# Gate and up products in Strassen's form for 20 of 22 row blocks, in a two-layer encoder step

**Profiler page.** How to read it: one execution, slowest core, us unless ns; L and a number is a source line. 1 busy time by engine, 2 the same in 40 slices (tenths; PEclk the granted TensorE clock), 3 DMA queues, 4 the chain that set the end, 5 groups by cost and what they waited for, 6 DMA issues and landing times.

```text
span 2998.3 us, 42431 instructions
## 1 busy us (share of the span) xinstructions
PE 2856.9 (95%) x16174; PEld 2454.1 (82%) x16174; DVE 1467.8 (49%) x2596; ACT 993.9 (33%) x1272; POOL 645.9 (22%) x280
## 2 busy tenths in 40 slices
PE   5999989999999999999999989899999999999997
PEld 2778733379999999999987976334999999999997
DVE  7757677785452534524544767763422122222124
ACT  4247746533221211111233565563332111121112
POOL 1411410011222231222242034000112212222221
PEclk9999989999999999999999999899999999999999
DMA  5412100242222222212241311002111111111112
GB/s 219 135 68 85 37 22 1 58 162 84 84 84 70 84 70 84 82 59 84 77 140 46 120 43 37 1 1 64 43 43 42 43 49 39 53 42 44 47 37 84
DMA packets 64439, 199.77 MB, mean 67 GB/s; under 512 B 16464, under 2 KB 16720, under 8 KB 63184
## 3 DMA queue, kind: packets, MB, share of 16 engines
q1 hardware_dynamic: 63280, 194.19, 19.4%
q10 hardware_dynamic: 1056, 4.19, 0.3%
HBM read 186.28 MB, written 11.54 MB: 66 GB/s over the span
## 4 chain that ended last, share of the span: by engine, by line
issue 43%; PE 31%; DVE 10%; ACT 7%; POOL 6%; DVEq 2%; DMA 1%; ACTq 0%; POOLq 0%; SPq 0%
PE ps L992 21%; POOL w_lo L619 5%; ACT notsel L781 5%; PE ps L1250 2%; PE ps L1234 1%; DVE smax L1738 1%; PE ps L1043 1%; DVE hf L1402 1%; DMA w_ada<-in_w_ada 1%; PE ps L1106 1%; PE ps L1218 1%; PE ps L1238 1%; DVE s_cand L1534 1%; PE ps L1240 1%; DVE s_keep L1546 1%
## 5 line engine op out<-in xcount | busy, mean ns | idle before, releaser
L619 POOL TENSOR_TENSOR w_lo<-w_raw,w_hi 128x1024 fp32r<-128x1024 f32 x202 | 497.5, 2463 | 1854.6 <-ACT w_hi L732 1854.6
L992 PE MATMUL ps<-u_hi,w_hi 128*128 128x352 f32 (+1 forms) x2112 | 457.5, 325 | 2.1 <-ACT rstd L936 2.1
L992 PE MATMUL ps<-u_hi,w_lo 128*128 128x352 f32 (+1 forms) x2112 | 458.4, 325 | 0.0
L992 PE MATMUL ps<-u_lo,w_hi 128*128 128x352 f32 (+1 forms) x2112 | 455.6, 324 | 0.0
L732 ACT CAST w_hi<-w_raw 128x1024 fp32r<-128x1024 f32 x202 | 211.1, 1045 | 535.8 <-PE ps L992 347.4
L992 PEld LDWEIGHTS ps<-u_hi,w_hi 128*128 128x128 f32 x2112 | 362.1, 189 | 3.7 <-ACT rstd L936 2.7
L992 PEld LDWEIGHTS ps<-u_lo,w_hi 128*128 128x128 f32 x2112 | 361.0, 189 | 0.0
L992 PEld LDWEIGHTS ps<-u_hi,w_lo 128*128 128x128 f32 x2112 | 360.9, 189 | 0.0
L781 ACT ACTIVATE notsel<-score,s_cand 128x384 bf16<-128x384 f32 (+3 forms) x248 | 297.6, 1202 | 139.1 <-DVE s_cand L1534 139.0
L1836 DVE SCALAR_TENSOR_TENSOR x<-ps,mod,x 128x704 f32 (+3 forms) x240 | 125.5, 579 | 368.3 <-PE ps L992 364.0
L992 PE MATMUL ps<-a_hi,w_hi 128*128 128x352 f32 x1056 | 228.7, 325 | 3.5 <-POOL w_lo L619 2.5
(11 more groups left out here) (270 smaller groups left out, 4014.9 us busy)
## 6 DMA issues: line engine op xcount, KB each, us to landing
w_raw<-in_w_up SPq DMA_DIRECT2D x88, 512.0 KB, 3.4
w_ada<-in_w_ada SPq DMA_DIRECT2D x48, 512.0 KB, 5.0
w_raw<-in_w_in SPq DMA_DIRECT2D x34, 512.0 KB, 3.5
cw<-in_convw SPq DMA_DIRECT2D x32, 512.0 KB, 5.3
ada_later<-in_w_ada SPq DMA_DIRECT2D x24, 512.0 KB, 3.7
w_raw<-in_w_down SPq DMA_DIRECT2D x32, 384.0 KB, 3.1
w_raw<-in_w_down SPq DMA_DIRECT2D x32, 320.0 KB, 2.9
w_raw<-in_w_out SPq DMA_DIRECT2D x16, 512.0 KB, 3.5
```

The costliest lines, as they stand in the source:

```text
L619: nc.gpsimd.tensor_tensor(w_lo[slot][:], w_raw[:], w_hi[slot][:].bitcast(F32), ALU.subtract)\
L992: last = nc.tensor.matmul(ps[:, bank + t, 0:w], wt[slot][:, kk, :], mv[:, kk, t * TW:t * TW + w], start=(at == 0 and p == 0), stop=(at == ...
```

**Timings so far.**

| quantity | before |
|---|---|
| median of three runs | 3000.76 us |
| the profiled execution | 2999.99 us, its span 2998.3 us |
| TensorE matmul busy | 2856.9 us (95%) |
| VectorE, ScalarE, GpSimd busy | 1467.8 us (49%), 993.9 us (33%), 645.9 us (22%) |
| granted TensorE clock, mean of the span | 0.984 |
| HBM traffic | 66 GB/s over the span |

**Reference program.**

```python
D_MODEL, SEQ, DEC_SEQ, DEPTH = 1024, 1024, 32, 2
D_FF = 2816                                   # 22 row blocks of 128
...
for l in range(DEPTH):
    mod = cond @ w_ada[l] + b_ada[l]          # 48 blocks of 128, six vectors
    sh1, sc1, ga1, sh2, sc2, ga2 = [m[:, None, :] for m in jnp.split(mod, N_MOD, axis=-1)]
    h = rmsnorm(x, g_norm1[l]) * (1.0 + sc1) + sh1
    z = h @ w_in[l]
    ...                                       # three mixers: gating, sparse attention, convolution
    x = x + ga1 * mix
    h2 = rmsnorm(x, g_norm2[l]) * (1.0 + sc2) + sh2
    x = x + ga2 * ((jax.nn.silu(h2 @ w_gate[l]) * (h2 @ w_up[l])) @ w_down[l])
```

**Patch.** The activations of the second norm are stored as `ub`: two halves of the features (4 blocks each) by two halves of the tokens (528 tokens each and four spare columns, 532 in all), hi and lo. Gate and up weights of one row block are treated as a 2x2 matrix of blocks (gate, up by feature half). For row blocks 2 to 21 seven products (Winograd's variant of Strassen's method) replace eight: each is 4 feature blocks x 3 (hi·hi, hi·lo, lo·hi) x 2 column tiles of 266. Sums of activations (`tf`, split into `tb`) are made once in a layer, sums of weights for each row block (GpSimd and VectorE), and VectorE and ScalarE add the products up. Row blocks 0 and 1 stay as plain products, in four column tiles of 266. Down products run after every second row block, for two rows at a time, with 352 columns as before. The feed-forward stages are now written out instead of looped. Of the `mod` strips, only 16 are computed in the first layer's feed-forward; in the second layer 24 more are computed beside its projections and attention and 8 beside its output projection, as the first layer did before.

```diff
-GROUPS = (6, 5, 6, 5)
+PLAIN = 2
+NM, NG = FF - PLAIN, FF // 2
+HALF = SEQ // 2 + DEC // 2 + 4
+HT = HALF // 2
...
+STAGES = [("M", 2), ("D", 0)] + [st for n in range(1, NG - 1) for st in (("M", 2 * n + 1), ("M", 2 * n + 2), ("D", n))] \
+    + [("M", FF - 1), ("D", NG - 1)]
...
+    def load_later(l, n0, n1):
...
-            if l == 0 and j in ADA_AT:
+            if j in ADA_AT:
                 n0 = sum(n for at, n in ADA_AT.items() if at < j)
-                modulate_later(n0, n0 + ADA_AT[j])
+                modulate_later(l, n0, n0 + ADA_AT[j])
             for n in range(*PAIRS_IN.get(j + 1, (0, 0))):
...
+        def entry_lo(sn, e):
+            n = ENTRY0[sn] + e
+            pool.wait_ge(e_hi_ready.sem, e_hi_ready.at(l, n + 1))
+            if STAGES[sn][0] == "M" and e in (E_S3, E_S4):
+                pool.wait_ge(dve_sum.sem, dve_sum.at(l, 2 * (STAGES[sn][1] - PLAIN) + 2))
+            if STAGES[sn][0] == "M" and e in (E_S1, E_S2, E_S3, E_S4):
+                src = e_sum[n % 4][:]
+            else:
+                src, which = raw_of(sn, e)
+            nc.gpsimd.tensor_tensor(e_lo[n % 4][:], src, e_hi[n % 4][:].bitcast(F32), ALU.subtract)\
+                .then_inc(e_ready.sem, 1)
...
+            entry_lo(sn, E_A11)
+            entry_lo(sn, E_A12)
+            m = i - PLAIN
+            n = ENTRY0[sn] + E_S2
+            slot_free(n)
+            for s in range(2):
+                pool.wait_ge(raw_loaded[s].sem, raw_loaded[s].at(l, (sn + 1) * DMA))
+            nc.gpsimd.tensor_tensor(e_sum[n % 4][:], raw_b[:, 0:4, :], w_raw[:, 0:4, :], ALU.subtract).then_inc(half_sum.sem, 1)
+            pool.wait_ge(half_sum.sem, half_sum.at(l, m + 1))
+            nc.gpsimd.tensor_tensor(e_sum[n % 4][:], e_sum[n % 4][:], raw_b[:, 4:8, :], ALU.add).then_inc(pool_sum.sem, 1)
+            entry_lo(sn, E_S2)
+            n = ENTRY0[sn] + E_S1
+            slot_free(n)
+            nc.gpsimd.tensor_tensor(e_sum[n % 4][:], raw_b[:, 0:4, :], raw_b[:, 4:8, :], ALU.add).then_inc(pool_sum.sem, 1)
+            for e in (E_S1, E_A22, E_S3, E_S4):
+                entry_lo(sn, e)
...
+        def entry_hi(sn, e):
+            n = ENTRY0[sn] + e
+            if n >= 4:
+                act.wait_ge(ff_done.sem, ff_done.at(l, ENTRY_USED[n - 4]))
+            else:
+                act.wait_ge(w_used.sem, w_used.at(l, FIRST_FF + 3 + n // 2))
+            kind, i = STAGES[sn]
+            if kind == "M" and e in (E_S2, E_S1):
+                act.wait_ge(pool_sum.sem, pool_sum.at(l, 2 * (i - PLAIN) + 1 + (e == E_S1)))
+                src = e_sum[n % 4][:]
+            elif kind == "M" and e in (E_S3, E_S4):
+                act.wait_ge(dve_sum.sem, dve_sum.at(l, 2 * (i - PLAIN) + 1 + (e == E_S4)))
+                src = e_sum[n % 4][:]
+            else:
+                src, which = raw_of(sn, e)
+                act.wait_ge(raw_loaded[which].sem, raw_loaded[which].at(l, (sn + 1) * DMA))
+            nc.scalar.copy(e_hi[n % 4][:], src).then_inc(e_hi_ready.sem, 1)
...
+        for sn, (kind, i) in enumerate(STAGES):
+            if kind == "M":
+                m = i - PLAIN
+                act.wait_ge(act_ready.sem, act_ready.at(l, 2 * i - 1))
+                act.wait_ge(ff_done.sem, ff_done.at(l, UNIT0[sn] + U_P1))
+                act.drain()
+                nc.scalar.copy(gate_f[:, 0, :].rearrange("p (a b) -> p a b", a=2), in_b).then_inc(snapped.sem, 1)
+                entry_hi(sn, E_S1)
+                entry_hi(sn, E_A22)
+                if i % 2 == 0:
+                    acted_hi(i - 1)
+                silu(i, 0)
+                act.wait_ge(act_ready.sem, act_ready.at(l, 2 * i))
+                act.wait_ge(ff_done.sem, ff_done.at(l, UNIT0[sn] + U_P6))
+                nc.scalar.copy(gate_f[:, 1, :].rearrange("p (a b) -> p a b", a=2), in_b).then_inc(snapped.sem, 1)
+                entry_hi(sn, E_S3)
+                entry_hi(sn, E_S4)
+                if STAGES[sn + 1][0] == "D":
+                    for e in range(4):
+                        entry_hi(sn + 1, e)
+                else:
+                    for e in (E_A11, E_A12, E_S2):
+                        entry_hi(sn + 1, e)
+                silu(i, 1)
+                if i == FF - 1:
+                    acted_hi(i)
...
+        def plain(j, slot, banks):
+            pe.wait_ge(w_ready.sem, w_ready.at(l, j + 1))
+            for kk in range(KD):
+                if j == FIRST_FF:
+                    pe.wait_ge(u_ready.sem, u_ready.at(l, kk + 1))
+                hi = [ub_hi(kk)[:, half] for half in range(2)]
+                lo = [ub_lo(kk)[:, half] for half in range(2)]
+                for p, (wt, mv) in enumerate(((w_hi, hi), (w_hi, lo), (w_lo, hi))):
+                    for t, bank in enumerate(banks):
+                        last = nc.tensor.matmul(ps[:, bank, 0:HT], wt[slot][:, kk, :],
+                                                mv[t // 2][:, t % 2 * HT:t % 2 * HT + HT],
+                                                start=(kk == 0 and p == 0), stop=(kk == KD - 1 and p == 2))
+                if kk == KD - 1:
+                    last.then_inc(w_used.sem, 1)
+                if j == FIRST_FF + 3 and kk == 3:
+                    last.then_inc(b12_dead.sem, 1)
+                if j == FIRST_FF:
+                    rms2(kk)
...
+        plain(FIRST_FF + 1, 1, (3, 4, 2, 5))
+        pe.wait_ge(gate_scaled.sem, gate_scaled.at(l, 2))
+        plain(FIRST_FF + 2, 0, (0, 1, 6, 7))
+        pe.wait_ge(up_taken.sem, up_taken.at(l, 1))
+        plain(FIRST_FF + 3, 1, (3, 4, 2, 5))
+        def product(sn, e, hi, lo, banks, first, final):
+            n = ENTRY0[sn] + e
+            pe.wait_ge(e_ready.sem, e_ready.at(l, n + 1))
+            for j in range(4):
+                for p, (wt, mv) in enumerate(((e_hi, hi), (e_hi, lo), (e_lo, hi))):
+                    for t, bank in enumerate(banks):
+                        last = nc.tensor.matmul(ps[:, bank, 0:HT], wt[n % 4][:, j, :], mv[:, j, t * HT:t * HT + HT],
+                                                start=(first and j == 0 and p == 0), stop=(final and j == 3 and p == 2),
+                                                skip_group_check=True)
+            last.then_inc(ff_done.sem, 1)
+        def fed(sn, d, rows):
+            for at, f in enumerate(rows):
+                n = ENTRY0[sn] + d // 2
+                for p, (wt, mv) in enumerate(((e_hi, a_hi), (e_hi, a_lo), (e_lo, a_hi))):
+                    for t in range(NT):
+                        last = nc.tensor.matmul(ps[:, 3 * (d % 2) + t, 0:TW], wt[n % 4][:, 2 * (d % 2) + f, :],
+                                                mv[f][:, t * TW:t * TW + TW],
+                                                start=(f == 0 and p == 0), stop=(f == 1 and p == 2))
+            if rows[-1] == 1:
+                last.then_inc(ff_done.sem, 1)
+        for sn, (kind, i) in enumerate(STAGES):
+            if kind == "M":
+                m = i - PLAIN
+                after = STAGES[sn - 1] if sn else None
+                if after is None:
+                    pe.wait_ge(gate_scaled.sem, gate_scaled.at(l, 2 * PLAIN))
+                elif after[0] == "M":
+                    pe.wait_ge(up_taken.sem, up_taken.at(l, i))
+                else:
+                    pe.wait_ge(x_fed.sem, x_fed.at(l, KD * after[1] + KD - 1))
+                product(sn, E_A11, ub[:, 0], ub[:, 3], (0, 1), True, False)
+                if after is not None:
+                    pe.wait_ge(a_taken.sem, a_taken.at(l, 2 * m))
+                product(sn, E_A12, ub[:, 1], ub[:, 4], (6, 7), True, True)
+                pe.wait_ge(snapped.sem, snapped.at(l, 2 * m + 1))
+                if after is None:
+                    pe.wait_ge(t_ready.sem, t_ready.at(l, 5))
+                product(sn, E_S2, tb[:, T2], tb[:, 4 + T2], (0, 1), False, False)
+                if after is None:
+                    pe.wait_ge(up_taken.sem, up_taken.at(l, PLAIN))
+                    pe.wait_ge(t_ready.sem, t_ready.at(l, 6))
+                elif after[0] == "D":
+                    pe.wait_ge(x_fed.sem, x_fed.at(l, KD * after[1] + KD))
+                product(sn, E_S1, tb[:, T1], tb[:, 4 + T1], (3, 4), True, True)
+                if after is None:
+                    pe.wait_ge(t_ready.sem, t_ready.at(l, 7))
+                product(sn, E_A22, tb[:, T4], tb[:, 4 + T4], (2, 5), True, True)
+                if after is None:
+                    pe.wait_ge(t_ready.sem, t_ready.at(l, 8))
+                pe.wait_ge(snapped.sem, snapped.at(l, 2 * m + 2))
+                product(sn, E_S3, tb[:, T3], tb[:, 4 + T3], (0, 1), False, True)
+                pe.wait_ge(a_taken.sem, a_taken.at(l, 2 * m + 1))
+                product(sn, E_S4, ub[:, 2], ub[:, 5], (6, 7), True, True)
+                continue
+            pe.wait_ge(up_taken.sem, up_taken.at(l, STAGES[sn - 1][1] + 1))
+            for d in range(KD):
+                if d % 2 == 0:
```

(131 more changed lines are left out.)

374 lines of the change are left out of this document (221 added, 153 removed).

**Outcome.** The edit hardly moved the run time (+0.41%).

The kernel after took 3013.56 us (median) against 3001.27 us before, a ratio of 1.0041 with a 95% interval of 1.0031 to 1.0050: slower by 0.4%, where 2936 us had been forecast. The profiled execution took 3013.64 us. One of the 14 executions took 9361.76 us, at a granted clock of 1.0; it is not in the ratio, and no run shows why.

A forecast was written before the change was run, and what follows sets the result against it. TensorE was taken to bound the feed-forward blocks. 3000.8 - 86 (seven products) + 4 (plain row blocks) + 12 (other engines on the path) + 5.5 (modulation strips) gave about 2936 us, range 2898 to 2978.

The forecast's parts named there:

- the down products keep their matmuls: Down products of the feed-forward blocks: their matmuls stay unchanged; no cost for them stands in the sum.
- The other engines should follow: Feed-forward blocks: engines besides TensorE keep up; GpSimd 12 us in 21, VectorE's down-step additions 3 x 0.58 us in 2.9.
- The last row block's end, 4 us a layer: Last row block of each layer: scaling, silu, product and split behind its last product add about 4 us a layer.
- The sums of activations, 2 us a layer: Feed-forward blocks: sums of activations add perhaps 2 us a layer to the path, part of 12 us together.
- The pace: Gate and up matmuls: 266 columns start every 126.0 ns against 161.9 for 352, saving 2.14 us in each of 40 row blocks.
- weight loads that hold every matmul at 162 ns: Feed-forward rival: weight loads, not columns, set the pace; row block 27.2 us, time about 3205 us; slower overall had chance 0.06.
- The moved modulation strips: Strips moved into the second layer cost what they cost the first: 5.5 us.

**Why the prediction was wrong.**

**Main cause.** The change made the kernel 0.4% slower (3001.3 to 3013.6 us) because the down stages lost 67 us, while the gate and up products gained 60 us and the moved modulation strips cost 6. Over the 23.15 us that their matmuls take, the 20 down stages inside the layers lost 47.5 us and the two last ones 27; the stages before were 8 us over theirs in all. In the 20 stages VectorE was late to free TensorE's banks, since the end of the row block before stood ahead of the additions into `x`, and since its operations were stretched beside GpSimd. With only the order of that work changed, the kernel took 2967.9 us (ratio to before 0.988); with the order kept and GpSimd's work in these stages taken away, it took 2964.4 us, and VectorE's two stretched groups fell from 4.17 to 2.24 us. In both, TensorE's wait of 1.6 to 1.9 us in each of the 20 stages was gone, so the wait needs both the order and the stretching.

**The step that failed: "the down products keep their matmuls", taken to mean that they cost no more, but for the end of each layer.** The matmuls did stay, at 23.15 us a stage without a wait. But the products of a stage use two sets of banks in turn, so the third can start only when VectorE has added the first into `x`. Before, VectorE also had the end of a row block to finish first: in one of the 8 long stages its first addition began 13.5 us behind the first matmul. With six row blocks, 8.7 us, in each product the third was due only at 17.5 us. After, there are 22 stages of two row blocks, 2.9 us a product, so the third was due at 5.8 us and the addition began at 6.1. Measured were 25.0 to 26.8 us for 20 of them. This wait, one at each change from a row block to a down stage, was missing from the sum.

**"The other engines should follow" was argued from busy time:** GpSimd's 12 us in a row block of 21, and VectorE's additions of 1.74 us in a down step of 2.9. Measured were 14 us (28.0 in a pair of row blocks of 42.8) and 1.57 us, and neither engine was overloaded: with another order all 20 stages ran at 23.15 us. What counted was when a given operation came in VectorE's order, and how long it took beside GpSimd, where a scaling of 0.71 us took up to 1.8 us, and a sum of 1.27 us up to 3.5 us. The prediction gave neither of these operations a duration.

**The last row block's end, 4 us a layer: too small.** The two last stages took 36.6 us each, 13.5 us over their matmuls. The wait for the row block's split alone was 5.3 us, and the step then ran at 4.07 us, since the addition, ScalarE's square and its sum came one after the other. Before, a step had the matmuls of five row blocks over it, 7.3 us (5 x 9 x 161.9 ns). With the squares summed one step later the kernel took 3001.4 us, 12 us less.

**The sums of activations, 2 us a layer: too small.** The four plain strips of a layer (gate and up of row blocks 0 and 1) took 60.0 us, where 192 matmuls for each of the two row blocks at 124 ns make 47.6, and the norm's own sums 1.5. VectorE's sums were stretched by GpSimd, and the fourth strip's weights stood behind GpSimd's subtractions (a wait of 4.5 us, with the granted clock at 0.50 for 4.8 us behind it). With those subtractions left out, the strips took 51.6 us and the kernel 2995.3 us, 18 us less.

**The pace was right:** a matmul of 266 columns started every 124 ns (forecast 126). An undisturbed row block took 20.85 us against 23.4 before. So the main way to a slower kernel that was named, weight loads that hold every matmul at 162 ns, didn't occur. 40 row blocks took 854.9 us, 21 more than 40 x 20.85. The first of each layer lost about 2 us, and the 18 pairs that follow each other without a down stage between about 1 us each, 0.6 of it where the second block's second product waits for VectorE. Taking that addition earlier didn't help, as TensorE then waited for ScalarE's copy at the next product (12.5 us in 18 waits). What order would cure it stays open; it wasn't tried. The pace before, 161.9 ns, had been read from rows of the output projection (`m_hi`) and not of the feed-forward block; there it was 162.3 ns, so nothing hung on that.

**The moved modulation strips were right:** 5.8 us in the second layer, forecast 5.5. The rows named for it make 6.1 (1471.0 against 1464.9).

Together: 59 us of the miss of 77 are the down stages, 18 the gate and up stages. With both reorderings of VectorE's work at the down stages and the earlier gate addition, the kernel took 2963.0 us, and the subtractions on GpSimd were worth 18 us by themselves. No run has all of these, and that work can't be left out of a complete kernel, so how near to 2936 us the products can come isn't shown.

**What to carry to other kernels.**

When TensorE work is cut into shorter stages, go through each change of stage and ask what the engine that frees the banks still has ahead of the operation that frees them; its busy share doesn't say. Put the operation that another engine waits for first, and finish the work that nobody waits for yet behind it. Then look where that work now meets others: with the waits at the down stages gone, 13 us more of waiting showed between row blocks in the execution profiled. And take durations for VectorE operations with both inputs in SBUF from rows where GpSimd works at the same time, if it will.

**What the runs showed of the hardware.**

- VectorE and GpSimd stretch each other. A `tensor_tensor` of 128x1064 with both inputs in SBUF took 1.27 us alone and 3.3 to 3.5 us beside GpSimd's subtractions, whose own 128x1064 then took 13.88 / 4 = 3.5 us (2.6 by an estimate from 1.27 us for 512 columns alone). An addition of 128x532 that reads one input from PSUM kept its 0.71 us with GpSimd at work. The Trainium skill, "SBUF — State Buffer", section "Who interferes with whom", says that a VectorE instruction with two SBUF inputs contends with a GpSimd instruction that reads SBUF, and calls the ports that they share an exclusive lock. The trace agrees, in both directions: two scalings that began 0.1 us behind a GpSimd subtraction took 2.38 us instead of 1.42, while the subtraction kept 1.29 us; two GpSimd subtractions that began behind a VectorE product with both inputs in SBUF took 4.38 us instead of 2.54.
- A wait of 1.86 us on TensorE cost, in four of 20 stages, another 1.5 us (26.8 instead of 25.3 us), since the granted clock fell behind it. The stretches around one of them, engine by engine, with the granted clock behind the five engines:

```profile
1018.00:1028.00 10.00, 10.00 (x75) 10.00 (x74) 9.00 (x13) 2.75 (x5) 6.41 (x5) 1.00 0.18 60
1028.00:1032.00 4.00, 2.14 (x11) 1.87 (x10) 3.40 (x7) 1.18 (x3) 1.27 (x1) 0.90 0.75 307
1032.00:1036.00 4.00, 4.00 (x19) 4.00 (x19) 0.61 (x3) 0.00 (x0) 0.00 (x0) 0.67 0.00 0
```

The clock was full up to the wait, and 0.67 of it on average from 1032 to 1036 us, where TensorE was busy throughout: part of the stretch at the lower of its levels, 1.2 instead of 2.4 GHz. In the other three of the four stages it fell too, and in the 16 others a wait of 1.6 to 1.9 us had no such effect. Behind the longer waits it fell in both layers: behind the 4.5 us in the plain strips it was 0.50 from 780.6 to 785.4 us, behind the 5.3 us in the last down stage 0.50 from 1486 to 1492 us.
